# Moving-operand layout of the last feed-forward stage and the second mixer's output product: high and low part side by side

## The diff under test

In the last feed-forward stage and in the second mixer's output product, the low part lies beside the high part in one tile: columns 0 to 255 of a_hi and h_hi hold the high part, columns 256 to 511 the low part. One pass of the high weight covers all 512 columns, and the pass of the low weight covers the first 256. A bank then holds two halves that have to be summed. In gate/up steps VectorE sums them with a tensor_reduce each for gate and up, into SBUF, and silu and the multiplication read the sums. In output slabs two scalar_tensor_tensor operations of 256 columns, one for each half, add to xT, the second behind a wait for the first. The first two slabs of the stage keep three passes of 256 columns. The other stages are as they were.

```diff
+        HIGH_PART, LOW_PART = half(0), half(1)
...
# ScalarE, ffn
-                            act.wait_ge(slab_done, i + (w + j + 1))
-                            act.activation(sil[:, (f + j) % 2, 0:nt], ps[2 * ((f + j) % 2)][:, 0:nt],
-                                           ACT.Silu).then_inc(sil_ready, 1)
+                            if nt == LAT:
+                                act.wait_ge(gate_sum, i + (f - s * FFN_STEPS + j + 1))
+                                gated = sil[:, (f + j) % 2, LAT:TOK]
+                            else:
+                                act.wait_ge(slab_done, i + (w + j + 1))
+                                gated = ps[2 * ((f + j) % 2)][:]
+                            act.activation(sil[:, (f + j) % 2, 0:nt], gated, ACT.Silu).then_inc(sil_ready, 1)
...
# VectorE, out_tiles
-                    for v in range(nt // LAT):
-                        c = slice(v * LAT, (v + 1) * LAT)
+                    for n in range(2):
+                        v = n if nt == TOK else 0
...
+                        if nt == LAT and n:
+                            done = 2 * (b + j - B_MLA) + t + 1
+                            dve.wait_ge(high_added, done if i is None else i * 2 + done)
+                        last = dve.scalar_tensor_tensor(out=x, in0=bank[:, half(n)], scalar=g, in1=x,
                                                         op0=ALU.mult, op1=ALU.add)
+                        if nt == LAT and n == 0:
+                            last.then_inc(high_added, 1)
...
+            def two_parts(dst, bank):
+
+                return dve.tensor_reduce(dst, bank[:].rearrange("p (a n) -> p n a", a=2), AX.X, ALU.add)
...
# VectorE, ffn
+                            up = ps[2 * slot + 1][:, 0:nt]
+                            if nt == LAT:
+                                dve.wait_ge(slab_done, i + (w + j + 1))
+                                two_parts(sil[:, slot, LAT:TOK], ps[2 * slot]).then_inc(gate_sum, 1)
+                                up = prod[:, slot, LAT:TOK]
+                                two_parts(up, ps[2 * slot + 1]).then_inc(up_sum, 1)
+                                dve.wait_ge(up_sum, i + (f - s * FFN_STEPS + j + 1))
                             dve.wait_ge(sil_ready, i + (f + j + 1))
-                            dve.tensor_tensor(prod[:, slot, 0:nt], sil[:, slot, 0:nt], ps[2 * slot + 1][:, 0:nt],
+                            dve.tensor_tensor(prod[:, slot, 0:nt], sil[:, slot, 0:nt], up,
                                               ALU.mult).then_inc(pair_free, 1)
...
-                            lo = h_lo[:, ds(i + j, 1), 0:nt].rearrange("p a n -> p (a n)")
+                            lo = h_lo[:, ds(i + j, 1), 0:nt] if nt == TOK else h_hi[:, ds(i + j, 1), LOW_PART]
+                            lo = lo.rearrange("p a n -> p (a n)")
...
# TensorE
+            def two_passes(bank, lhs_hi, lhs_lo, rhs, start, stop):
+
+                pe.matmul(bank[:], lhs_hi, rhs, start=start, stop=False, skip_group_check=True)
+                return pe.matmul(bank[:, HIGH_PART], lhs_lo, rhs[:, HIGH_PART], start=False, stop=stop,
+                                 skip_group_check=True)
...
# TensorE, ffn
-                                    pe.matmul(bank, hi, a_hi[:, k, 0:nt], start=k == 0, stop=False,
-                                              skip_group_check=True)
-                                    pe.matmul(bank, hi, a_lo[:, k, 0:nt], start=False, stop=False,
-                                              skip_group_check=True)
+                                    pe.matmul(bank[:], hi, a_hi[:, k], start=k == 0, stop=False, skip_group_check=True)
+                                    if nt == TOK:
+                                        pe.matmul(bank[:], hi, a_lo[:, k], start=False, stop=False,
+                                                  skip_group_check=True)
```

More of the change, by code:

```diff
@@ L233, in build @@
         sil_ready = sem("sil_ready")
+        gate_sum = sem("gate_sum")
+        up_sum = sem("up_sum")
+        high_added = sem("high_added")
         hhi_ready = sem("hhi_ready")
@@ L412, in ab_out @@
             return buf[:, O_TILE[t], which * P:which * P + n]
-        def mla_out(buf, p):
-            return buf[:, p, 0:LAT]
         block = ctx.enter_context(nc.Block())
@@ L661, in pieces, with attention @@
                 last.then_inc(piece_hi, 1)
-            def attention(units, u0, factor, pt_hi_buf, out_to):
+            def attention(units, u0, factor, pt_hi_buf):
                 for i in range(len(units) + 5):
@@ L682, in attention @@
                         act.wait_ge(pv_done, u0 // 2 + p + 1)
-                        act.activation(out_to(a_hi, p), ps[O_BANK[p % 2]][:, 0:LAT], ACT.Copy).then_inc(ot_hi, 1)
+                        act.activation(a_hi[:, p, HIGH_PART], ps[O_BANK[p % 2]][:, 0:LAT], ACT.Copy).then_inc(ot_hi, 1)
             act.wait_ge(in_cond, 16)
@@ L880, in _ @@
             step_pieces(2, len(MLA_STEPS))
-            attention(MLA_UNITS, len(AB_UNITS), (NOPE + ROPE) ** -0.5, MLA_PT[0], mla_out)
+            attention(MLA_UNITS, len(AB_UNITS), (NOPE + ROPE) ** -0.5, MLA_PT[0])
             lat_tail("ffn3", W_MLA + 6, B_MLA)
@@ L999, in low_tiles @@
                     dve.wait_ge(nhi_ready, base + k + 1)
-                    dve.scalar_tensor_tensor(out=a_lo[:, k, half(v)], in0=scaled[:, k], scalar=shift[:, s, v, k:k + 1],
+                    dst = a_hi[:, k, LOW_PART] if name == "ffn3" else a_lo[:, k, half(v)]
+                    dve.scalar_tensor_tensor(out=dst, in0=scaled[:, k], scalar=shift[:, s, v, k:k + 1],
                                              in1=a_hi[:, k, half(v)].bitcast(F32),
@@ L1075, in out_tiles @@
                     m = 2 * j + t if i is None else i * 2 + (2 * j + t)
-                    for v in range(nt // LAT):
-                        c = slice(v * LAT, (v + 1) * LAT)
+                    for n in range(2):
+                        v = n if nt == TOK else 0
                         if i is None:
-                            x, g = xT[:, m, c], gate[:, s, v, m:m + 1]
+                            x, g = xT[:, m, half(v)], gate[:, s, v, m:m + 1]
                         else:
-                            x, g = xT[:, ds(m, 1), c].rearrange("p a n -> p (a n)"), gate[:, s, v, ds(m, 1)]
-                        last = dve.scalar_tensor_tensor(out=x, in0=bank[:, c], scalar=g, in1=x,
+                            x, g = xT[:, ds(m, 1), half(v)].rearrange("p a n -> p (a n)"), gate[:, s, v, ds(m, 1)]
+                        if nt == LAT and n:
+                            done = 2 * (b + j - B_MLA) + t + 1
+                            dve.wait_ge(high_added, done if i is None else i * 2 + done)
+                        last = dve.scalar_tensor_tensor(out=x, in0=bank[:, half(n)], scalar=g, in1=x,
                                                         op0=ALU.mult, op1=ALU.add)
+                        if nt == LAT and n == 0:
+                            last.then_inc(high_added, 1)
                     last.then_inc(out_free[t], 1)
@@ L1223, in glu, with attention @@
                                          op1=ALU.mult).then_inc(glu_done, 1)
-            def attention(units, u0, factor, pt_hi_buf, pt_lo_buf, out_to):
+            def attention(units, u0, factor, pt_hi_buf, pt_lo_buf):
                 for i in range(len(units) + 6):
@@ L1250, in attention @@
                         dve.wait_ge(ot_hi, u0 // 2 + p + 1)
-                        dve.tensor_tensor(out_to(a_lo, p), ps[O_BANK[p % 2]][:, 0:LAT], out_to(a_hi, p).bitcast(F32),
-                                          ALU.subtract).then_inc(ot_lo, 1)
+                        dve.tensor_tensor(a_hi[:, p, LOW_PART], ps[O_BANK[p % 2]][:, 0:LAT],
+                                          a_hi[:, p, HIGH_PART].bitcast(F32), ALU.subtract).then_inc(ot_lo, 1)
             dve.memset(rt[:], 0.0).then_inc(out_free[0], 2)
@@ L1421, in _ @@
                 pieces(j, MLA_PIECES[j - N_AB])
-            attention(MLA_UNITS, len(AB_UNITS), (NOPE + ROPE) ** -0.5, *MLA_PT, mla_out)
+            attention(MLA_UNITS, len(AB_UNITS), (NOPE + ROPE) ** -0.5, *MLA_PT)
             dve.wait_ge(lo_ready, W_MLA + 8)
@@ L1455, in sweep @@
                 lhs, rhs = (w_lo if part == 2 else w_hi), (a_lo if part == 1 else a_hi)
+                c = half(v)
+                if name == "ffn3" and part == 1:
+                    rhs, c = a_hi, LOW_PART
                 for k in tiles:
@@ L1462, in sweep @@
                         c0 = t * HALF + k * P
-                        last = pe.matmul(ps[banks[t]][:, half(v)], lhs[:, w % 2, c0:c0 + P], rhs[:, k, half(v)],
+                        last = pe.matmul(ps[banks[t]][:, c], lhs[:, w % 2, c0:c0 + P], rhs[:, k, c],
                                          start=part == 0 and k == 0, stop=part == 2 and k == DT - 1,
@@ L1532, in product @@
                 def product(t, k):
```

(26 more changed lines are left out.)

## The program it belongs to

```python
def swiglu(h, w_in, w_out):
    g, u = jnp.split(h @ w_in, 2, axis=-1)
    return (jax.nn.silu(g) * u) @ w_out

def ffn_sublayer(x, g, shift, scale, gate, w_in, w_out):
    return x + FFN_RES * gate * swiglu(modulate(rms_norm(x, g), shift, scale), w_in, w_out)
...
    o = lax.map(block, jnp.arange(nb))
    ox = jnp.moveaxis(o, 0, 1).reshape(B, S, -1) @ w_o
...
        x = x + mx[5] * ox
        x = ffn_sublayer(x, g_norm[i, 2], mx[6], mx[7], mx[8], ffn_w_in[i, 1], ffn_w_out[i, 1])
...
    return rms_norm(x, g_final)
```

## The kernel as it stood

| What | Before |
|---|---|
| time, median of 3 runs | 1757.38 us (1756.47 to 1757.97) |
| the profiled execution's own time | 1756.43 us |
| span of the profile | 1754.6 us |
| PE, DVE, ACT busy over the span | 95%, 65%, 35% |
| chain that ended last | PE 85%, DVE 8%, ACT 2% |
| 1640 to 1680 us: PE, DVE, ACT busy | 39.97, 22.65, 16.86 us of 40 |
| 1640 to 1680 us: granted clock, DMA share | 1.00, 0.52 |

### One profiled run, no edit

The page is one execution under the profiler, slowest core; times in us unless marked ns, Lnnn a source line. Parts: engine busy times, 40 slices in busy tenths (PEclk is TensorE's granted clock), DMA queues, the critical chain, the costliest instruction groups (busy, mean ns, idle before and its releaser), DMA issues.

```text
span 1754.6 us, 24415 instructions
## 1 busy us (share of the span) xinstructions
PE 1671.9 (95%) x9083; PEld 1433.1 (82%) x9083; DVE 1136.1 (65%) x1931; ACT 612.2 (35%) x827; POOL 142.2 (8%) x85
## 2 busy tenths in 40 slices
PE   5999999999899899999999999999999879989996
PEld 4788888889676698888888888888888867989996
DVE  5777778777574578777777863653334875565555
ACT  3321221234664433212212332222223445444434
POOL 0000000002884100000000000000000122000000
PEclk9999999999999899999999999999999979989999
DMA  7655555532111025555555323422323212135553
GB/s 287 268 202 192 192 192 190 198 138 79 66 49 48 25 93 208 191 192 193 195 192 196 122 96 143 147 93 96 107 86 118 93 53 72 45 128 189 179 181 120
DMA packets 46005, 248.02 MB, mean 141 GB/s; under 512 B 5232, under 2 KB 6384, under 8 KB 25456
## 3 DMA queue, kind: packets, MB, share of 16 engines
q1 hardware_dynamic: 45936, 247.08, 39.2%
HBM read 246.01 MB, written 1.05 MB: 141 GB/s over the span
## 4 chain that ended last, share of the span: by engine, by line
PE 85%; DVE 8%; POOL 2%; ACT 2%; issue 2%; DMA 1%; ACTq 0%; SPq 0%; DVEq 0%; POOLq 0%
PE ps L1609 15%; PE ps L1611 15%; PE ps L1618 15%; PE ps L1437 10%; PE ps L1438 10%; PE ps L1439 10%; PE ps L1463 3%; POOL spare L516 2%; DVE w_lo L1089 1%; PE ps L1706 1%; PE ps L1645 1%; PE ps L1778 1%; PE ps L1664 1%; DVE work L992 1%; DVE a_lo L1000 1%
## 5 line engine op out<-in xcount | busy, mean ns | idle before, releaser
L1609 PE MATMUL ps<-a_hi,w_hi 128*128 128x512 f32 (+1 forms) x1280 | 451.5, 363 | 3.1 <-ACT w_hi L632 3.1
L1611 PE MATMUL ps<-a_lo,w_hi 128*128 128x512 f32 (+1 forms) x1280 | 451.1, 363 | 0.0
L1089 DVE TENSOR_TENSOR w_lo<-raw,w_hi 128x2048 fp32r<-128x2048 f32 x144 | 329.3, 2289 | 86.6 <-ACT w_hi L632 49.1
L1437 PE MATMUL ps<-h_hi,w_lo 128*128 128x512 f32 (+1 forms) x824 | 285.2, 346 | 2.8 <-DVE w_lo L1089 2.7
L1438 PE MATMUL ps<-h_lo,w_hi 128*128 128x512 f32 (+1 forms) x824 | 283.4, 344 | 0.0
L1439 PE MATMUL ps<-h_hi,w_hi 128*128 128x512 f32 (+1 forms) x824 | 283.4, 344 | 0.0
L1609 PEld LDWEIGHTS ps<-a_hi,w_hi 128*128 128x128 f32 x1280 | 241.6, 189 | 41.4 <-issue 2.4
L1611 PEld LDWEIGHTS ps<-a_lo,w_hi 128*128 128x128 f32 x1280 | 241.6, 189 | 37.3
L1618 PE MATMUL ps<-a_hi,w_lo 128*128 128x512 f32 (+1 forms) x1280 | 269.0, 362 | 0.0
L1618 PEld LDWEIGHTS ps<-a_hi,w_lo 128*128 128x128 f32 x1280 | 220.0, 189 | 37.4
L626 ACT ACTIVATE work<-ps 128x512 f32<-128x512 f32 (+1 forms) x88 | 47.9, 544 | 487.4 <-PE ps L1618 467.0
(11 more groups left out here) (251 smaller groups left out, 1899.8 us busy)
## 6 DMA issues: line engine op xcount, KB each, us to landing
raw<-wstream SPq DMA_DIRECT2D x159, 1024.0 KB, 4.9
mring<-wmod SPq DMA_DIRECT2D x144, 512.0 KB, 3.5
xT<-tokens SPq DMA_DIRECT2D x4, 512.0 KB, 5.4
cb<-cond SPq DMA_DIRECT2D x1, 1024.0 KB, 6.6
out<-spare SPq DMA_DIRECT2D x8, 128.0 KB, 2.0
cst<-consts SPq DMA_DIRECT2D x1, 449.0 KB, 7.2
vec<-vecs SPq DMA_DIRECT2D x1, 174.0 KB, 7.1
ccol<-cond_cols SPq DMA_DIRECT2D x1, 8.0 KB, 1.7
```

The costliest lines, as they stand in the source:

```text
L1089: dve.tensor_tensor(w_lo[:, slot], raw[:, slot], w_hi[:, slot].bitcast(F32), ALU.subtract).then_inc(lo_ready, 1)
L1437: pe.matmul(dst, lhs_lo, rhs_hi, start=start, stop=False, skip_group_check=True)
L1609: pe.matmul(bank, hi, a_hi[:, k, 0:nt], start=k == 0, stop=False, skip_group_check=True)
L1611: pe.matmul(bank, hi, a_lo[:, k, 0:nt], start=False, stop=False, skip_group_check=True)
```

## Expected

PE was taken as the bound until reductions made the DVE/ACT chain about 6.45 us against 5.66. Losses of 7.5 + 5 + 5 us by group, PE gain included, gave +17.5 us: 1775 us, range 1767 to 1784.

## On the chip

The edit cost 1.2% of the run time.

The changed kernel took 1778.22 us (median of 4 runs, 1777.61 to 1778.90); the kernel before took 1757.14 us (4 runs). The ratio is 1.012, 95% interval 1.0108 to 1.0132: 21.1 us slower. The profiled execution has a span of 1775.8 us, 21.2 us more than before.

A forecast was written before the change was run, and what follows sets the result against it.

The forecast's parts named there:

- the chain: Gate/up slabs: DVE and ACT work up to the end of w_lo, 5.6 us, forecast to become about 6.45 against PE's 5.66.
- PE gains little: Gate/up slabs: a 512-column pass takes 234 ns against 240 for two of 256; 0.1 us a slab, 3 us in all.
- The ring's length: Gate/up step: two reductions, about 1.35 us, ahead of the multiplication, only silu hiding behind the second; about 6.45 us.
- The lag and its places: DVE falls behind in gate/up slabs, so PE waits for w_hi there and for late w_lo at changes to output slabs.
- 3 us ahead of the first output slab: At each change to output slabs PE waits for the late w_lo, 3 us for the first, about 0.8 for the second.
- the lag of VectorE: Gate/up slabs: DVE's lag grows 0.8 us a step, present from the first group's start; PE soon waits in every slab.
- 4 and 1.5: Loss in us of the gate/up slabs of the first and second groups, from PE waiting for w_hi.
- the 5 us of the last group: Last group and shorter output slabs of six tiles, with four additions instead of two, lose about 5 us.
- pauses might cost some clock: Pauses of PE may cost some granted clock on top of the summed loss; no size given.
- The way to the other side: Reductions take about 0.35 us each, silu hides, only PE's 3 us are seen: 1754 us; chance of faster 0.03.

## Afterwards

### Why the prediction was right

The forecast was 1775 us, from 1767 to 1784, which is 17.5 us more than before, on the ground that the added reductions lengthen a chain of VectorE and ScalarE past PE's step. The kernel took 1778.22 us, and the chain did what was forecast.

**The main cause.** The change made the kernel 21.1 us slower (1757.14 to 1778.22) because the two reductions that add the halves of the gate and of the up bank stand on a ring of work of VectorE and ScalarE that was already almost as long as PE's step. The ring is: the reductions (1.4 us up to the multiplication), the multiplication, the copy to h_hi, the copy to w_hi and the subtraction that makes w_lo, always by the same two engines in the same order. It grew to 6.42 us a gate/up slab, PE's own step shrank from 5.76 to 5.57, and PE waited for the difference. With only the reductions left out of the changed kernel (the product of the high weight and the low part is then missing from gate and up) it took 1754.05 us, 24.2 us less. With three narrow gate/up passes in place of the wide one the kernel took 1776.14 us with the reductions and 1758.26 without, 17.9 us less. The wide pass gives 3.5 us against the kernel before, and only where the reductions are left out.

**It is what waits for what, not how busy VectorE is.** In the changed kernel VectorE was busy 31.46 of 48.1 us in the second group, 65%. With the same instructions, but w_hi made ahead of h_hi and w_lo ahead of the hidden low part, the ring was 5.52 us, PE ran at 5.57 a gate/up slab without waits, and the kernel took 1758.04 us, though VectorE, with the same work in a shorter step, was now busy 22.38 of 30 us, 75%. The Trainium skill's page Perfetto Trace Analysis, section "Identifying the Most-Contended Engine", says to find the bottleneck engine by occupancy. Here that would be PE, busy 45.78 of the 48.1 us, and yet PE's quicker step bought nothing as long as the reductions stood on the ring: the gate/up segments took the same with it and without it (51.12 and 51.28 us in the second group). What limited was a ring across two engines, neither of which was busy all the time.

**PE gains little.** The prediction read 234 ns for a pass of 512 columns against 240 for two of 256, and took 0.1 us a slab. It measured 0.19 us (5.57 against 5.76). This term was too small by half: the 234 ns came from another part of the kernel, and in the gate/up slabs sixteen wide passes took 3.65 us from the first start to the first narrow one (the kernel without the reductions), 228 ns each, where two narrow ones took 240. It was worth 0.2 us at most in any group's gate/up slabs, as the ring hides it.

**The ring's length.** Forecast 6.45 us from two reductions of 691 ns each and 5.1 us from the multiplication to the end of w_lo; measured 6.42.

**The lag and its places.** The forecast had 3 us ahead of the first output slab of a group and 0.8 us ahead of the second. Measured: 3.04, 3.05 and 2.84 us ahead of the first, and 0.55 and 0.41 ahead of the second in groups 2 and 3; in group 1 there was none, as PE's first output slab was slow. The forecast had the lag of VectorE grow from slab to slab until PE waits: PE waited in every slab of the first group, but only from the fifth on in the second. Without the wait ahead of the output slabs the first group, head included, lost 4.2 us and the second 1.8, where the forecast had 4 and 1.5. It gave no working for these two, nor for the 5 us of the last group. By groups, with their output slabs, the forecast was 7.5, 5 and 5 us; measured were 9.3 (with the head), 5.2 and 5.2 (with the final norm).

**What lay outside the sum.** The first group lost 1.8 us more than forecast. After the 3.04 us wait PE ran its next 6 us at a granted clock of 0.50, 1.2 GHz, with 19 passes in place of 32; the forecast had said only that pauses might cost some clock, with no price. The four output slabs there took 25.10 us, against 23.44, with 0.62 us of waiting in it, in the kernel with narrow passes, whose clock did not fall. The second mixer's output, which the forecast left out, lost 0.6 us with its norm: its passes took 0.3 us less, but the norm's first sum came 0.9 us later behind the doubled additions. Together with 1.0 us that lies ahead of the changed part, read here as spread between executions, these make up nearly all of the way from the 17.5 us forecast to the 21.1 measured.

**The way to the other side.** The forecast gave 1754 us to the case that a reduction takes 0.35 us and the chain stays within 5.7. The reduction took 683 ns. By the forecast's own addition the chain would even so have been 5.1 us and two times 0.35, 5.8, longer than PE's step. The kernel without any reductions took 1754.05 us; that it is the same number says nothing of quick reductions.

**Output slabs.** Their doubled additions were a rival for the cause. With the wide pass and the doubled additions only there, the kernel took 1758.26 us, the same as before within the interval (0.9993 to 1.0012).

### What to carry to other kernels

Before work is moved from the busiest engine to one with free time, walk the ring of waits that the new work joins, from a buffer's release to its next release, and compare its length with the busiest engine's step: here about 5.6 against 5.76 us left 0.2 us of room, and 0.8 us was added. Put what feeds the bottleneck engine first in each helper's order and what is needed last at the end; here that order alone was worth 20 us. It only won back the loss: with it the change stands at 1758.04 us against 1757.51 before. Whether the kernel before would gain by the same order was not tried. Merging two passes of 256 columns into one of 512 gave only 5% on those passes and 3% on a slab (5.76 to 5.57 us), 3.5 us over the whole kernel, so here it pays only if adding the halves costs nothing on that ring.

### What the runs showed of the hardware that was not expected

The granted clock after a wait is not told by the length of the wait. In the changed kernel waits of 3.04, 3.05 and 2.84 us of PE were followed by a clock of 0.50, 1.00 and 0.69 over the next 6, 6 and 5.5 us; with the narrow passes waits of 2.84, 2.85 and 2.65 us were followed by 1.00 each time. So nearly equal waits came with either clock. The lower clock of the third wait did not show in the total: from there to the final norm's sum both kernels took 23.40 us. Ahead of them PE had short waits in the slabs just before, about 0.6 us each in the changed kernel (all slabs of the first group, the last four of the second, the last two of the third) and 0.4 in the other (all, the last three, the last one). Which of these differences decides was not tried.
